# Attention column sums taken for eight key tiles at a time, with a ring of twelve probability tiles and w_out loaded behind the last unit

## The edit

Column sums are taken once for eight key tiles, in sixteen successive matmuls (four sets of four), and PT has twelve buffers. Eight of them lie where w_out lay, so w_out is loaded once the last unit's column sums are done. ScalarE waits for the block that frees its buffer. The epilogue's pieces stand after key tiles 4, 9, 17 and 27.

```diff
--- before.py
+++ after.py
@@ -1426,9 +1426,15 @@
     pb, ps, attT = c.pb, c.ps, c.attT
     kT = m.sb("kT", [128, 4, T], BF16); qT = m.sb("qT", [128, 4, NOWN], BF16); vA = m.sb("vA", [128, 32, 512], BF16)
     qTh = m.sb("qTh", [128, 4], BF16)
-    NPT = 4
+    NPT = 12
+
+    NB = 8
+
+    hi = m.hi
     woutb = c.woutb = m.top("woutb", [128, 8, D], BF16)
-    PT = [m.sb(f"PT{i}", [128, 1024], BF16) for i in range(NPT)]
+    lo = m.hi; m.hi = hi
+    PT = [m.sb(f"PT{i}", [128, 1024], BF16) for i in range(4)] + [m.top(f"PT{i}", [128, 1024], BF16) for i in range(4, NPT)]
+    assert m.hi == lo
     PTh = m.sb("PTh", [128, 2, 32, 4], BF16)
     wab = [m.sb(f"wab{i}", [128, 8, 256], F32) for i in range(2)]
     o1 = m.sb("o1", [128, 512], F32); o2 = m.sb("o2", [128, 512], F32); dsum = m.sb("dsum", [128, 512], F32)
@@ -1496,15 +1502,16 @@
             sp.dma_start(out=wab[i % 2][:], in_=wav[:, :, 2048 + i * 256:2048 + (i + 1) * 256]).then_inc(w_in[i % 2].s, 16)
 
     def pool_prog():
-        wov = c.wout_d.rearrange("(kc p) n -> p kc n", p=128)
-        for q2 in range(2):
-            pool.dma_start(out=woutb[:, :, q2 * 512:(q2 + 1) * 512], in_=wov[:, :, q2 * 512:(q2 + 1) * 512]).then_inc(c.wo_in.s, 16)
         pool.memset(ones_b[:], 1.0).then_inc(init.s, 1)
         for i in range(2):
             pool.memset(sel[i][:], 0.0).then_inc(init.s, 1)
         for i in range(4):
             pool.memset(sel[i % 2][32 * i:32 * i + 1, :], 1.0)._wait_ge(init.s, init.at(2 + i)).then_inc(init.s, 1)
         pool.memset(attT[:, :, 2048:NQ], 0.0)._wait_ge(init.s, init.at(6)).then_inc(attz.s, 1)
+        wov = c.wout_d.rearrange("(kc p) n -> p kc n", p=128)
+        pool.wait_ge(pv_rd.s, pv_rd.at(32 // NB * NU - 1))
+        for q2 in range(2):
+            pool.dma_start(out=woutb[:, :, q2 * 512:(q2 + 1) * 512], in_=wov[:, :, q2 * 512:(q2 + 1) * 512]).then_inc(c.wo_in.s, 16)
 
     def epi(u, k):
 
@@ -1572,12 +1579,13 @@
                 if kt == 0 and u > 0 and sub == 1:
                     pe.wait_ge(o_cp.s, o_cp.at(3 * u - 3))
                 pe.matmul(bank(sub, u)[:, :], lhsT=vA[:, kt, h * 128:(h + 1) * 128], rhs=PT[i % NPT][:, sub * 512:(sub + 1) * 512], start=kt == 0, stop=kt == 31)
-            if kt % 2 == 1:
-                if kt == 1 and u > 0:
+            if kt % NB == NB - 1:
+                if kt == NB - 1 and u > 0:
                     pe.wait_ge(o_cp.s, o_cp.at(3 * u - 2))
-                for k in range(4):
-                    src = PT[(i - 1 + k // 2) % NPT][:, (k % 2) * 512:(k % 2 + 1) * 512]
-                    ins = pe.matmul(bank(2, u)[32 * k:32 * k + 32, :], lhsT=ones_b[:, 0:32], rhs=src, start=kt == 1, stop=kt == 31)
+                for b in range(NB // 2):
+                    for k in range(4):
+                        src = PT[(i - NB + 1 + 2 * b + k // 2) % NPT][:, (k % 2) * 512:(k % 2 + 1) * 512]
+                        ins = pe.matmul(bank(2, u)[32 * k:32 * k + 32, :], lhsT=ones_b[:, 0:32], rhs=src, start=kt == NB - 1 and b == 0, stop=kt == 31 and b == NB // 2 - 1)
                 ins.then_inc(pv_rd.s, 1)
 
         pe.wait_ge(init.s, init.at(6))
@@ -1591,8 +1599,8 @@
                 pv_halo(u)
                 continue
             pv_mm(n)
-            if u > 0 and kt in (4, 9, 16, 23):
-                epi(u - 1, (4, 9, 16, 23).index(kt))
+            if u > 0 and kt in (4, 9, 17, 27):
+                epi(u - 1, (4, 9, 17, 27).index(kt))
             if (u, kt) == (HU, 31):
                 pe.matmul(bank(3, u)[:, 16:20], lhsT=c.ONES, rhs=sqh[:], start=True, stop=True)._wait_ge(h_sq.s, h_sq.at(0)).then_inc(h_ms.s, 1)
 
@@ -1609,8 +1617,8 @@
                                scale=0.125)._wait_ge(sc_ok.s, sc_ok.at(n)).then_inc(pt_ok.s, 1)
                 continue
             i = NPV[n]
-            if i >= NPT and i % 2 == 0:
-                act.wait_ge(pv_rd.s, pv_rd.at((i - NPT) // 2))
+            if i >= NPT:
+                act.wait_ge(pv_rd.s, pv_rd.at((i - NPT) // NB))
             act.activation(out=PT[i % NPT][:], in_=ps[:, b:b + 1024], func=AF.Exp, scale=0.125)._wait_ge(sc_ok.s, sc_ok.at(n)).then_inc(pt_ok.s, 1)
             if (u, kt) == (HU + 1, 10):
                 act.activation(out=rsh[:], in_=rsh[:], func=AF.Ln)._wait_ge(h_me.s, h_me.at(0)).then_inc(h_ln.s, 1)
@@ -1648,7 +1656,7 @@
                 dve_ada(i)
             if u == HU:
                 dve_halo()
-            dve.wait_ge(pv_rd.s, pv_rd.at(16 * u + 15))
+            dve.wait_ge(pv_rd.s, pv_rd.at(32 // NB * (u + 1) - 1))
             if u > 0:
                 dve.wait_ge(at_ok.s, at_ok.at(u - 1))
             for role, dst in enumerate((o1, o2, dsum)):
@@ -1675,7 +1683,7 @@
 
     c.last_epi = lambda k: epi(NU - 1, k)
     c.at_ok, c.o_cp, c.ada_s, c.pv_rd, c.ah_ok = at_ok, o_cp, ada_s, pv_rd, h_cp
-    c.NU = NU
+    c.NU, c.NPV = NU, 32 // NB * NU
     c.old = old + [s.close(n) for s, n in ((init, 7), (attz, 1), (sc_ok, N), (h_pv, 1), (h_sq, 1), (h_ms, 1), (h_me, 1), (h_ln, 1), (h_rs, 1))]
     c.old16 = old16 + [s.close(n) for s, n in [(x, 1) for x in k_in + v_in + q_in] + [(qh_in, 4)] + [(x, 8) for x in w_in]] + c.kv_done
 
@@ -1732,7 +1740,7 @@
 
     def sp_prog():
 
-        sp.wait_ge(c.pv_rd.s, c.pv_rd.at(16 * c.NU - 1))
+        sp.wait_ge(c.pv_rd.s, c.pv_rd.at(c.NPV - 1))
         sp.dma_start(out=brow[0][:], in_=c.bada_d[:, 2 * D:3 * D].to_broadcast([128, D])).then_inc(b_in[0].s, 16)
         for t in range(4):
             sp.dma_start(out=xt[t][:], in_=c.x_d[t * 128:(t + 1) * 128, :]).then_inc(x_in[t].s, 16)
```

## The program it belongs to

```python
def block(q_blk):
    sc = jnp.einsum('bqhd,bkhd->bhqk', q_blk, k).astype(jnp.float32) * scale
    p = jax.nn.softmax(sc, axis=-1).reshape(b, ATT_HEADS, 2, Q_BLOCK, s)
    a = p[:, :, 0] - lam * p[:, :, 1]
    return jnp.einsum('bhqk,bkhe->bqhe', a.astype(v.dtype), v)
...
o = rmsnorm(o, subln_w) * (1.0 - lam_init)
...
mix = jnp.concatenate([att, ssm], axis=-1) @ w_out[l]
x = x + g1 * mix
```

## Baseline

| | |
|---|---|
| time, median of 3 runs | 1948.89 us (1947.37 to 2112.31) |
| profiled execution | 1954.65 us, span of its slowest core (core 3) 1953.6 us |
| spans of the 8 cores | 1934.5 to 1953.6 us |
| TensorE (PE) busy, share of the span | 88% |
| ScalarE (ACT) busy | 54%; the 512 exponentials 501.6 us, 121.8 us idle ahead of them |
| VectorE (DVE) busy | 50% |
| column sums on TensorE, 1024 matmuls | 102.9 us busy |
| PV on TensorE, 1024 matmuls | 314.7 us busy |
| scores on TensorE, 1024 matmuls | 201.5 us busy |
| first score matmul, first PV, last column sums start | 721.76, 731.46, 1335.88 us |

### Its profile

The page is one execution under the profiler, slowest core; times in us unless marked ns, Lnnn a source line. Parts: engine busy times, 40 slices in busy tenths (PEclk is TensorE's granted clock), DMA queues, the critical chain, the costliest instruction groups (busy, mean ns, idle before and its releaser), DMA issues.

```text
span 1953.6 us, 26714 instructions; the slowest of 8 cores (1934.5 to 1953.6 us)
## 1 busy us (share of the span) xinstructions
PE 1711.3 (88%) x9747; PEld 749.9 (38%) x9747; DVE 976.8 (50%) x1327; ACT 1049.3 (54%) x1413; POOL 242.9 (12%) x243
## 2 busy tenths in 40 slices
PE   5998898876666619999999999998899999999998
PEld 2665554333333302223222222223474444444443
DVE  2234577457786711463555442344654554455544
ACT  1345676334444418886888888883334442144421
POOL 0100010034344300000000000000002331022200
PEclk8999999987888759998999999998999999999999
DMA  9864171230000056122111000003718995367712
GB/s 265 174 190 124 17 93 23 78 68 11 20 19 22 6 97 205 44 65 66 44 44 44 1 1 1 1 1 82 230 71 118 111 112 87 116 84 78 77 62 92
DMA packets 180510, 148.75 MB, mean 76 GB/s; under 512 B 112417, under 2 KB 160161, under 8 KB 179874
## 3 DMA queue, kind: packets, MB, share of 16 engines
q0 software_dynamic: 118608, 40.92, 19.4%
q1 hardware_dynamic: 59698, 104.03, 16.9%
q10 hardware_dynamic: 2080, 2.10, 0.4%
HBM read 160.14 MB, written 27.79 MB: 96 GB/s over the span
## 4 chain that ended last, share of the span: by engine, by line
PE 72%; DVE 10%; DMA 5%; issue 5%; ACT 4%; SPq 1%; POOL 1%; DVEq 0%; ACTq 0%; POOLq 0%
PE ps L1574 13%; PE ps L1996 8%; PE ps L1548 7%; PE ps L1977 7%; PE ps L1985 7%; PE ps L151 4%; PE ps L1580 4%; PE ps L440 4%; PE ps L1767 3%; PE ps L993 3%; DVE adas L1631 2%; PE ps L418 1%; PE ps L402 1%; DMA vA<-vs 1%; DMA qhs<-qhst 1%
## 5 line engine op out<-in xcount | busy, mean ns | idle before, releaser
L1614 ACT ACTIVATE PT<-ps 128x1024 bf16<-128x1024 f32 x512 | 501.6, 1022 | 121.8 <-PE ps L1548 103.4
L1574 PE MATMUL ps<-PT,vA 128*128 128x512 bf16 x1024 | 314.7, 387 | 13.8 <-DMA vA<-vs 7.2
L1548 PE MATMUL ps<-qT,kT 64*128 64x512 bf16 x1024 | 201.5, 391 | 21.3 <-DMA kT<-kTs 20.4
L1977 PE MATMUL ps<-h2T,wgb 128*128 128x512 bf16 (+1 forms) x880 | 163.3, 336 | 2.1 <-DVEq L65 1.2
L1985 PE MATMUL ps<-h2T,wub 128*128 128x512 bf16 x704 | 161.9, 384 | 3.7 <-DMA wub<-w_ffn_in 3.7
L1996 PE MATMUL ps<-wfob,actT 128*128 128x512 bf16 x704 | 156.6, 386 | 7.5 <-DVE actT L2047 7.5
L1548 PEld LDWEIGHTS ps<-qT,kT 64*128 64x128 bf16 x1024 | 49.2, 93 | 201.7 <-issue 201.5
L1574 PEld LDWEIGHTS ps<-PT,vA 128*128 128x128 bf16 x1024 | 59.4, 97 | 134.9 <-issue 134.9
L1977 PEld LDWEIGHTS ps<-h2T,wgb 128*128 128x128 bf16 x880 | 76.2, 97 | 91.1 <-issue 4.2
L2017 ACT ACTIVATE facc<-facc 128x1024 f32<-128x1024 f32 x44 | 46.5, 1057 | 116.5 <-DVE facc L2036 116.5
L1996 PEld LDWEIGHTS ps<-wfob,actT 128*128 128x128 bf16 x704 | 69.8, 99 | 94.3 <-issue 14.2
(11 more groups left out here) (341 smaller groups left out, 2675.7 us busy)
## 6 DMA issues: line engine op xcount, KB each, us to landing
xt<-x SPq DMA_DIRECT2D x48, 512.0 KB, 5.9
wab<-w_ada SPq DMA_DIRECT2D x22, 1024.0 KB, 16.6
wgb<-w_ffn_in POOLq DMA_DIRECT2D x44, 256.0 KB, 4.8
wub<-w_ffn_in POOLq DMA_DIRECT2D x44, 256.0 KB, 5.7
x1s<-x1t SPq DMA_DIRECT2D x16, 512.0 KB, 6.7
xr<-x1s SPq DMA_DIRECT2D x16, 512.0 KB, 3.3
out<-ot SPq DMA_DIRECT2D x16, 512.0 KB
wfob<-w_ffn_out POOLq DMA_DIRECT2D x22, 256.0 KB, 7.0
```

The costliest lines, as they stand in the source:

```text
L1548: ins = pe.matmul(pb[2 * (n % 2) + sub][:, :], lhsT=kT[prt, h, kt * 128:(kt + 1) * 128], rhs=qT[prt, h, qg * 512:(qg + 1) * 512], start=Tr ...
L1574: pe.matmul(bank(sub, u)[:, :], lhsT=vA[:, kt, h * 128:(h + 1) * 128], rhs=PT[i % NPT][:, sub * 512:(sub + 1) * 512], start=kt == 0, stop= ...
L1614: act.activation(out=PT[i % NPT][:], in_=ps[:, b:b + 1024], func=AF.Exp, scale=0.125)._wait_ge(sc_ok.s, sc_ok.at(n)).then_inc(pt_ok.s, 1)
L1977: ins = pe.matmul(pb[k % 2][:, 0:r1 - r0], lhsT=wgb[wj][:, kc, :], rhs=h2T[:, kc, t0 - 1 + r0:t0 - 1 + r1], start=kc == 0, stop=kc == 7)
```

## Measured

Run time went up by 1.3%.

The changed kernel took 1976.1 us (median of 4 runs, 1972.4 to 1981.25) beside 1952.8 us for the kernel before on the same chip: ratio 1.0131, 95% interval 1.0088 to 1.0173, so about 26 us slower. One of the four executions of the kernel before (2112.31 us) fell into a slower state of the chip; the ratio leaves it out, the median has it in. The time is outside the predicted range of 1928 to 1957 us.

What follows compares the result with a forecast made beforehand. The prediction took TensorE, never idle between groups at 1.03 us a tile, to bound the attention loop, ScalarE (1.01) barely faster. Blocks, start and end summed as 1948.9 - 8 - 9 + 9 = about 1941 us, range 1928 to 1957.

Steps and rivals of the forecast that it cites:

- the blocks of column sums: Attention loop: four column-sum groups run side by side save 22 us, 12 to 14 taken back, 8 to 9 us net.
- freeing the start of attention from the w_out load: Start of attention: with w_out no longer loading beside the first keys and values, values land 7 to 10 us earlier.
- waiting for it at the end: After the last unit: w_out lands near 1358, the last epilogue begins near 1361.5 instead of 1352.98, 8 to 10 us lost.
- forecast at 0.91: Whole kernel: chance 0.91 that the time stays within 2% of the kernel before; faster 0.04, slower 0.05.
- each changeover between kinds of matmul at 0.11 us: TensorE in the attention loop: 0.11 us of each matmul group is the changeover, not streaming.
- a block at 0.96 us: TensorE in the attention loop: four column-sum groups together cost 4(0.21)+0.11 = 0.96 us instead of 1.32.
- 12 to 14 back: Attention loop: part of the 22 us lost again, as ScalarE runs dry after blocks and TensorE waits for it between.
- ScalarE at 1.01 us a tile: Attention loop: ScalarE needs 6.04/6 = 1.01 us a tile, so TensorE (0.86) waits for it between blocks.
- The feared outcome: Column-sum blocks: weight loads not hidden, a block costs 1.32 us, nothing saved, ScalarE dry 10 us more; about 1960 us.
- 21.5 us from the issue to the first use of w_out: After the last unit: the late w_out load starts at about 1336.5 and lands near 1358.

## Review

### Why the prediction was wrong

The prediction was 1941 us: 8 to 9 us gained by the blocks of column sums, 9 gained by freeing the start of attention from the w_out load, 9 lost by waiting for it at the end. The kernel measured 1976.1 us, 1.0131 times the kernel before.

**The main cause was not in the sum.** The diff also moves the last of the four epilogue pieces on TensorE from behind key tile 23 to behind key tile 27. The prediction gave this move no term and no reason for leaving it out, and did not ask what waits behind the piece on VectorE. There, 7.8 us of modulation sums stand in program order between that piece's result and the copies of the next unit's banks, in eight of the 16 units. In the kernel before the copies started at 1003.10 us with VectorE busy up to that moment, and TensorE waited 0.64 us: no slack at all. Four tiles of 1.03 us on top of waits of about 0.5 us make 4.6 us, so the stall could have been worked out from the rows of the kernel before; with that move alone the kernel before stalled 4.60 to 4.74 us. In the changed kernel TensorE idled 4.0 to 4.4 us at the start of seven units, 32.4 us in all against 6.6 before, and each such unit took about 41.4 us instead of 36.1.

Three runs show it. Moving the piece alone, with nothing else of the change, took the kernel before from 1947.0 to 1992.1 us (1.0232 times). The change with the piece left at tile 23 took 1943.5 us (0.9979). The change with the piece at 27 and the modulation sums done ahead of it took 1935.9 us (0.9939). The order on VectorE is worth 1.0131 - 0.9939, about 37 us. That the time stayed within 2% of the kernel before, as forecast at 0.91, is luck: the gain of the blocks hid part of a loss that alone is 2.3%.

**The stalls cost more than their idle time.** From first to last PV the changed kernel took 626.7 us and the one with the sums moved 589.8; of these 36.9 us, 32.4 - 5.6 = 26.8 are idle time. The rest goes mostly with the clock. The windows of the kernel after around one stall (busy time of each engine, then granted clock, DMA share, GB/s):

```profile
1000.00:1006.50 6.50, 6.50 (x42) 1.92 (x40) 4.21 (x10) 5.57 (x6) 0.00 (x0) 1.00 0.00 0
1008.00:1011.00 3.00, 0.00 (x0) 0.00 (x0) 2.82 (x7) 0.00 (x0) 0.00 (x0) 1.00 0.64 174
1011.50:1016.00 4.50, 4.50 (x15) 0.88 (x15) 1.03 (x2) 2.76 (x3) 0.00 (x0) 0.62 0.88 266
1016.00:1020.00 4.00, 4.00 (x18) 1.12 (x16) 2.29 (x1) 3.30 (x5) 0.00 (x0) 1.00 0.18 58
```

After 4.4 us of idling TensorE is back at work, but its granted clock is 0.62 in the next 4.5 us, mostly the 1.2 GHz level, with 15 matmuls in 4.5 us against 18 in the following 4.0. At the later rate 20 would have run: as an estimate 1.1 us lost behind each stall, 8 of the 10 us. In the kernel before, the wait of 0.64 us at the same place left the clock at 1.00. By the Trainium skill (TensorE: Matmul & The Clock Gate, "What's actually happening") the engine's clock falls to half when it has been idle and rises after sustained work; the trace agrees, 1.00 ahead of the stall, 0.62 behind it, 1.00 again.

**The cost of a block was right, what it brings was forecast too low.** The prediction had each changeover between kinds of matmul at 0.11 us and a block at 0.96 us; it measured 0.98. By the Trainium skill (TensorEngine Tiling (Array Packing), "Key Properties") a change of tiling mode drains the engine; the trace fits in that sixteen column-sum matmuls in a row cost 0.98 us and four separate groups of four 1.32. Of the 22 us that this saves the prediction took 12 to 14 back, because it had ScalarE at 1.01 us a tile, slower than TensorE's 0.86 between the blocks. That 1.01 was read in a stretch where TensorE fed ScalarE a tile every 1.03 us; when it is not held up it starts a tile every 0.92 us (four exponentials in 3.77 us, one of them 1.02 long). By the Trainium skill (ScalarE: Activation LUTs, "What ACT_TABLE_LOAD costs") back-to-back activations overlap by about 0.093 us; the trace agrees, with 0.10. So less was taken back. With w_out late in both, first to last PV took 605.2 us without the blocks and 589.8 with them, the later piece and the sums moved: 15 us gained where 8 to 9 were forecast. With the piece at tile 23, right behind a block, the gain was 9 to 11 us; that this is near the forecast is chance. The feared outcome, sets of column sums whose weight loads are not hidden, did not come.

**Start and end were both under-sized, and nearly cancelled as forecast.** On the slowest core the time from the first load to the first PV fell from 24.9 to 15.8 us, 9.1 where 9 were forecast; but over the eight cores the median gain was 13.5 us. At the end 17.6 us were lost on the slowest core and 16.1 at the median, where 8 to 10 were forecast. The prediction took 21.5 us from the issue to the first use of w_out, about the printed landing time of the early load, 20.9 us. That figure is the median of two transfers of 14.2 and 27.6 us, and the first tile needs both; the late load took 27.4 us (issued at 1347.52, used at 1374.89), no slower than the early one. Then the first tile of the output projection ran at the lower clock level (granted clock 0.52 from 1374.5 to 1381 us): from its start to the piece behind it 6.3 us against 4.3. With w_out loaded late and nothing else changed, the kernel before became 0.36% slower, about 7 us net, where the prediction had zero.

As differences between measured kernels, the late load of w_out costs 7 us (1.0036), the blocks with the ring, the later pieces and the modulation sums ahead of the piece bring 19 (0.9939 against 1.0036), and the modulation sums behind it cost 37. That these make the measured 26 follows from how they are formed, and checks nothing. Of the 19 us, 15 are seen from first to last PV; where the others arose was not traced. The kernel before with its modulation sums moved was not run; TensorE's waits for the copies, 6.6 us there and 5.6 with the sums moved, leave little for it to gain.

### What to carry to other kernels

A small shift in one engine's order has to be followed to whatever waits behind it on the others: list what the receiving engine does between that step and the next thing that somebody waits for, and compare it with the time that is left. An engine that is busy half of the time can have no slack at one point of each round; here copies that started with no idle time ahead of them, while TensorE waited for them, were the sign. Work with no near deadline belongs into the wait ahead of a late step, not behind it: that reordering alone turned 1.3% slower into 0.6% faster.

A load moved to where its buffer becomes free is to be priced from the release to the first use, with everything else that starts there, and not by its landing time elsewhere. A landing time printed for two transfers is their median; what waits for both waits for the later one.

### What the runs showed of the hardware

- Each of the 14 stalls of 4.0 to 4.7 us on TensorE (seven in the changed kernel, seven in the kernel before with the piece late) was followed by a granted clock of 0.50 to 0.65 over the next 4.5 us, with 1.00 ahead of it. From first to last PV the time grew by 1.4 and 1.5 times the added idle time (36.9 us for 26.8, 43.9 for 28.7). Waits of 0.3 to 0.7 us did not lower the clock: it was 1.00 behind every one.
- Sixteen column-sum matmuls of 128x32 weights, each set of four on different partitions of one bank, took 0.98 us in a row. That is about 0.22 us a set after one changeover of 0.11, the pace of single PV matmuls (0.21 to 0.23), so the loads of their weights cost nothing that can be seen.
- An exponential over 128x1024 lasts 1.02 us in the records, but four in a row took 3.77 us: 0.92 us each. The pace of an engine is to be read from a row of its instructions while nothing holds it up, and not from the duration of one.
